# Routing each tile of tokens as its logits come, and loading two ring slots of the opening round in halves

## What was changed

The routing works tile by tile (`route_group`, `route_expert`): tile 0 and most of tile 1 before the last tile's logits, with the members counted in two parts. The first gather's list uses a selection of its own for the first two experts (`choose_first`), and the selection for all experts moves behind the low part of x. The exponentials of the combine weights stand behind the copies of `ple` on ScalarE and their sums in `place_weights`; one product of `ple` stands ahead of the last count, three ahead of the turn of x, and the last tile's two are formed side by side behind it. TensorE picks all slots before unit 2 and turns the weights before unit 3. In round 0, slots 4 and 5 are loaded for round 1 in two halves, each as soon as its own unit is done.

```diff
--- before.py
+++ after.py
@@ -253,6 +253,11 @@
         at += TILES * NE
         slot_no = win_flat[:, at:at + HALF // 2].bitcast(BF16)
         ext_flat = ext[:, :, :].rearrange("p g n -> p (g n)")
+
+        first_sel = spacer[:, 0:TILES * HALF].bitcast(BF16).rearrange("p (a s) -> p a s", s=HALF)
+        first_place = spacer[:, TILES * HALF:TILES * HALF + 2 * TILES].bitcast(BF16).rearrange(
+            "p (a d) -> p a d", d=2)
+        group_top = win_flat[:, 1152:1152 + 8 * TILES].rearrange("p (t n) -> p t n", t=TILES)
         taken = [432]
 
@@ -308,6 +313,7 @@
         wo_in = [sem(f"w_out_in{c}") for c in range(2)]
         gvb_in, bd_in = sem("gvb_in"), sem("bd_in")
         ple_in, last_in = sem("w_ple_in"), sem("last_half_in")
+        odd_in = {s: sem(f"odd_half_in{s}") for s in (4, 5)}
         raw_in = [sem(f"raw_in{s}") for s in range(RING)]
         second_in = sem("second_in")
@@ -461,6 +467,17 @@
                         sp.dma_start(ring[:, slot, :], src).then_inc(raw_in[slot], 16)
 
 
+            def load_halves(n, i, slots):
+
+                cut = UBLOCKS * BLOCK
+                for slot in slots:
+                    kind, of_b = ((0, 0), (1, 0), (2, -1), (0, 1), (1, 1), (2, 0))[slot]
+                    src = expert_w[kind][i * 2 + of_b]
+                    sp.wait_ge(unit_done, (n - 1) * UNITS + 2 * slot + 1)
+                    sp.dma_start(ring[:, slot, 0:cut], src[:, 0:cut]).then_inc(raw_in[slot], 16)
+                    sp.wait_ge(unit_done, (n - 1) * UNITS + 2 * slot + 2)
+                    sp.dma_start(ring[:, slot, cut:], src[:, cut:]).then_inc(odd_in[slot], 16)
+
             def store_mixer():
                 sp.wait_ge(hst_f, 2)
                 sp.dma_start(new_pool_prompt[0, 0], hp_out).then_inc(hst_out, 16)
@@ -502,7 +519,8 @@
                     sp.wait_ge(x_gath, 16)
                     sp.dma_start(second[:, :], expert_w[0][2]).then_inc(second_in, 16)
                     load_slots(n + 1, 2, (0,))
-                    load_slots(n + 1, 1, (1, 3, 4, 5))
+                    load_slots(n + 1, 1, (1, 3))
+                    load_halves(n + 1, 1, (4, 5))
                     load_slots(n + 2, 2, (1, 2))
                 else:
@@ -856,8 +874,7 @@
 
                 pe.wait_ge(nT_f, 3 + t + 1)
                 pe.wait_ge(rt_g, 1)
-                if t == TILES - 1:
-                    pe.wait_ge(lg_f, t)
+                need(pe, lg_f, t)
                 for k in range(KC):
                     last = mm(ps[0:ROWS[t], LOGIT_ROWS, t * (NG + NE):(t + 1) * (NG + NE)],
@@ -876,25 +893,36 @@
                     pe.wait_ge(ple_in, 16)
                     pe.wait_ge(nT_f, 6)
                     pe.wait_ge(half_f, 1)
-                need(pe, ple_f, n - 1 if n > 3 else 0)
                 for k in range(2):
                     done = mm(ps[0:ROWS[t], ple_bank[n], :], pT[:, k, t * P:t * P + ROWS[t]],
                               w_ple_sb[:, k, half * BLOCK:(half + 1) * BLOCK], start=k == 0, stop=k == 1)
                 done.then_inc(ple_s, 1)
 
-            for n in range(3):
-                ple_product(n)
-
-            pe.wait_ge(memb_s, 1)
+            def ple_last_product():
+
+                t = TILES - 1
+                pe.wait_ge(ple_f, 2 * t)
+                for k in range(2):
+                    for half in range(2):
+                        done = mm(ps[at_half(t, half), ple_bank[2 * t + half], :], pT[:, k, t * P:t * P + NS],
+                                  w_ple_sb[:, k, half * BLOCK:(half + 1) * BLOCK], start=k == 0, stop=k == 1)
+                done.then_inc(ple_s, 2)
+
+            def count_members(t):
+
+                for c in range(min(t + 1, TILES)):
+                    last = mm(ps[:, PLACES, t * NE:(t + 1) * NE], before if c == t else ones_b, memb[:, c, :],
+                              start=c == 0, stop=c == min(t, TILES - 1))
+                return last
+
             pe.wait_ge(const_s, 4)
-            for t in range(TILES):
-                for c in range(t + 1):
-                    mm(ps[:, PLACES, t * NE:(t + 1) * NE], before if c == t else ones_b, memb[:, c, :],
-                       start=c == 0, stop=c == t)
-            for c in range(TILES):
-                last = mm(ps[:, PLACES, TILES * NE:(TILES + 1) * NE], ones_b, memb[:, c, :],
-                          start=c == 0, stop=c == TILES - 1)
-            last.then_inc(pos_s, 1)
+            pe.wait_ge(memb_s, TILES - 1)
+            count_members(0)
+            count_members(1)
+            ple_product(0)
+            pe.wait_ge(memb_s, TILES)
+            count_members(2)
+            count_members(TILES).then_inc(pos_s, 1)
 
             def pick_slots(q, n):
@@ -902,9 +930,11 @@
                 pe.wait_ge(sel_r, 2 * q + n + 1)
                 for i in range(pairs_n):
                     for t in range(TILES):
-                        both = sel[:, t, 2 * i:2 * i + 2, :].rearrange("p e s -> p (e s)")
-                        last = mm(ps[:, bank, 3 * i:3 * i + 3], both, tok[:, t, :],
-                                  start=t == 0, stop=t == TILES - 1)
+                        both = sel[:, t, 2 * i:2 * i + 2, :]
+                        if isinstance(q, int) and n == 0:
+                            both = first_sel[:, 2 * t:2 * t + 2, :]
+                        last = mm(ps[:, bank, 3 * i:3 * i + 2 + n], both.rearrange("p e s -> p (e s)"),
+                                  tok[:, t, 0:2 + n], start=t == 0, stop=t == TILES - 1)
                 last.then_inc(idx_s, 1)
 
@@ -965,6 +995,8 @@
                         pe.wait_ge(hr_ready, x + 1)
                         need(pe, y_added, x)
                     if isinstance(n, int) and n == 0 and u == 2:
+                        pick_slots(q, 1)
+                    if isinstance(n, int) and n == 0 and u == 3:
                         turn_weights()
                     if first and u == 6:
                         pe.wait_ge(gu_copied, 2 * x + 1)
@@ -977,13 +1009,14 @@
             def one_pass(q):
                 pick_slots(q, 0)
                 if isinstance(q, int):
-                    ple_product(3)
-                    ple_product(4)
+                    for n in range(1, 4):
+                        ple_product(n)
                     pe.wait_ge(most_r, 1)
                 turn_x(q * ROUNDS)
-                pick_slots(q, 1)
                 if isinstance(q, int):
-                    ple_product(5)
+                    ple_last_product()
+                else:
+                    pick_slots(q, 1)
                 pe.wait_ge(pads, 1)
                 busiest = over_rounds(pe, q, step)
@@ -1127,15 +1160,18 @@
             act.wait_ge(hg_row_s, 1)
             act.wait_ge(rinv_s, 1)
             acti(hn_row[t], hn_row[t], ACT.Copy, scale=stat[0:r, 11, t:t + 1]).then_inc(normed, 1)
-            act.wait_ge(ex_in, 1)
-            acti(grp_w[:, :, :], grp_x[:, :, :], ACT.Exp).then_inc(ge_s, 1)
-            act.wait_ge(ex2_in, 1)
-            acti(e_2[:, :, :], m_t[:, :, :], ACT.Exp).then_inc(e2_s, 1)
+
+            def weight_exponents():
+
...
+                act.wait_ge(ex2_in, 1)
+                acti(e_2[:, :, :], m_t[:, :, :], ACT.Exp).then_inc(e2_s, 1)
 
             def copy_ple(n):
                 t, half = n // 2, n % 2
                 act.wait_ge(ple_s, n + 1)
-                acti(ple[0:ROWS[t], t, half * BLOCK:(half + 1) * BLOCK], ps[0:ROWS[t], ple_bank[n], :],
+                acti(ple[0:ROWS[t], t, half * BLOCK:(half + 1) * BLOCK], ps[at_half(t, half), ple_bank[n], :],
                      ACT.Copy).then_inc(ple_f, 1)
 
@@ -1175,6 +1211,8 @@
                         act.wait_ge(raw_in[u // 2], (q * PAIRS + i) * 16 + (0 if other_place else 16))
                 elif last:
                     act.wait_ge(last_in, q * 16 + 16)
+                elif isinstance(n, int) and n == 1 and u // 2 in odd_in:
+                    act.wait_ge(odd_in[u // 2], 16)
                 if u == 6 and isinstance(n, int) and n == 0:
                     act.wait_ge(ple_s, 2 * TILES)
@@ -1213,16 +1251,17 @@
                     act.wait_ge(lg_s, TILES)
                     high(0)
                     copy_ple(0)
+                    high(1)
                     copy_ple(1)
-                    high(1)
+                    high(2)
                     copy_ple(2)
                     copy_ple(3)
-                    high(2)
-                    copy_ple(4)
                     act.wait_ge(pads, 1)
                     high_x(n)
                     high(3)
+                    copy_ple(4)
                     copy_ple(5)
+                    weight_exponents()
                     high(6)
                     act.wait_ge(rows_r, 2)
                     act.wait_ge(comb_s, 1)
@@ -1483,14 +1522,48 @@
                 out, src = turned(t, ROWS[t], hn_bank[t])
                 V.tensor_copy(out, src).then_inc(nT_f, 1)
 
-            def read_logits(t):
+            lg, le = lg_all[:, :, 0:NG], lg_all[:, :, NG:NG + NE]
+
```

(178 more changed lines are left out.)

## What the kernel has to compute

```python
def hier_moe(x, w_rg, b_rg, w_re, b_re, w_eg, w_eu, w_ed):
    g_logits = (x @ w_rg + b_rg).astype(jnp.float32)
    g_prob = jax.nn.softmax(g_logits, axis=-1)
    _, g_idx = lax.top_k(g_logits, 1)                      # 1 of 4 groups
    e_logits = (x @ w_re + b_re).astype(jnp.float32).reshape(N, N_EXPERT_GROUPS, EXPERTS_PER_GROUP)
    e_sel = jnp.take_along_axis(e_logits, g_idx[:, :, None], axis=1)[:, 0]
    e_val, e_idx = lax.top_k(e_sel, TOP_K_INNER)           # 2 of its 8 experts
    e_w = jax.nn.softmax(e_val, axis=-1) * jnp.take_along_axis(g_prob, g_idx, axis=1)
    flat = g_idx * EXPERTS_PER_GROUP + e_idx
    combine = jnp.sum(jax.nn.one_hot(flat, N_EXPERTS, dtype=jnp.float32) * e_w[..., None], axis=1)
    for e in range(N_EXPERTS):                             # 32 experts, 1024 -> 512 -> 1024
        h = jax.nn.silu(x @ w_eg[e]) * (x @ w_eu[e])
        out = out + combine[:, e:e + 1] * (h @ w_ed[e]).astype(jnp.float32)
    return out.astype(x.dtype)

# decoder_layer, behind the mixer:
    h = x + jnp.concatenate([pool_out, gmlp_out], axis=-1) @ w_out
    hn = rmsnorm(h, g_ffn).reshape(B * L, D)
    h = h + hier_moe(hn, ...).reshape(B, L, D)
    gate = jax.nn.sigmoid((rmsnorm(h, g_ple) @ w_ple_gate).astype(jnp.float32))
    h = h + ((p @ w_ple).astype(jnp.float32) * gate).astype(h.dtype)
```

## The kernel as it stood

| | before |
|---|---|
| time, median of 3 | 671.9 us |
| profiled execution, its own time | 671.71 us |
| its span | 669.5 us |
| TensorE busy | 645.4 us (96%) |
| VectorE busy | 548.2 us (82%) |
| ScalarE busy | 480.4 us (72%) |
| GpSimd busy | 143.1 us (21%) |
| moved by DMA | 237.71 MB, mean 355 GB/s |
| mean granted TensorE clock | 0.995 |

### One profiled run, no edit

One profiled execution on the slowest core, in us unless ns is written; L12 is line 12 of the kernel. 1 busy time (PEld: TensorE's weight loads), 2 busy tenths in 40 slices (PEclk: granted clock), 3 DMA queues, 4 the chain that ended last, 5 costly groups with the idle time before them and its releaser, 6 DMA issues.

```text
span 669.5 us, 8763 instructions
## 1 busy us (share of the span) xinstructions
PE 645.4 (96%) x2861; PEld 450.2 (67%) x2861; DVE 548.2 (82%) x580; ACT 480.4 (72%) x458; POOL 143.1 (21%) x149
## 2 busy tenths in 40 slices
PE   9999999799999999999999999999999999998995
PEld 4567544376777787777778777777777777775342
DVE  3258123679999999999999999999899998998644
ACT  3210201659989898898989898988899898984443
POOL 4000000313151331314144141413223131311000
PEclk9999999899999999999999999999999999999998
DMA  9987933579899999999999999999999999998301
GB/s 295 388 290 290 397 136 140 173 296 364 326 390 427 428 429 427 428 428 426 428 425 430 426 428 428 426 430 426 431 424 428 425 428 429 428 379 295 133 17 63
DMA packets 32337, 237.71 MB, mean 355 GB/s; under 512 B 8924, under 2 KB 10268, under 8 KB 19509
## 3 DMA queue, kind: packets, MB, share of 16 engines
q1 hardware_dynamic: 26589, 231.33, 84.7%
q0 software_dynamic: 4624, 5.08, 2.2%
q10 hardware_dynamic: 1104, 1.05, 0.5%
HBM read 233.14 MB, written 14.17 MB: 369 GB/s over the span
## 4 chain that ended last, share of the span: by engine, by line
PE 67%; DMA 13%; DVE 9%; issue 5%; ACT 4%; DVEq 0%; POOL 0%; ACTq 0%; POOLq 0%; SPq 0%
PE ps L934 14%; PE ps L935 14%; DMA ring<-in_w_eu_dram 9%; PE ps L937 7%; DVE ring_low L1655 6%; PE ps L948 5%; PE ps L845 5%; PE ps L1046 5%; ACT hi L1182 3%; DMA ring<-in_w_eg_dram 3%; PE ps L712 3%; PE ps L751 3%; PE ps L758 3%; PE ps L745 3%; PE ps L881 1%
## 5 line engine op out<-in xcount | busy, mean ns | idle before, releaser
L1655 DVE TENSOR_TENSOR ring_low<-ring,hi 128x1536 fp32r<-128x1536 f32 (+1 forms) x189 | 373.6, 2016 | 15.4 <-ACT hi L1182 14.5
L1182 ACT ACTIVATE hi<-ring 128x1536 fp32r<-128x1536 f32 (+1 forms) x189 | 315.1, 1700 | 28.6 <-DMA ring<-in_w_eg_dram 8.6
L934 PE MATMUL ps<-hi,xr 128*128 128x512 f32 x444 | 194.5, 438 | 1.2 <-DVE ring_low L1655 1.2
L935 PE MATMUL ps<-ring_low,xr 128*128 128x512 f32 x441 | 172.9, 392 | 0.0
L653 POOL DMA_INDIRECT moe_rows<-yo,cur x30 | 57.5, 1915 | 293.7 <-DVE yo L1635 293.7
L934 PEld LDWEIGHTS ps<-hi,xr 128*128 128x128 f32 x444 | 83.4, 188 | 30.6 <-issue 10.9
L935 PEld LDWEIGHTS ps<-ring_low,xr 128*128 128x128 f32 x441 | 83.1, 188 | 26.3 <-issue 10.5
L934 PE MATMUL ps<-hi,hr 128*128 128x512 f32 x224 | 94.3, 421 | 6.7 <-DVE hr L1666 5.6
L935 PE MATMUL ps<-ring_low,hr 128*128 128x512 f32 x224 | 87.8, 392 | 0.0
L1190 ACT ACTIVATE gu<-ps 128x512 f32<-128x512 f32 x64 | 70.6, 1103 | 3.8 <-PE ps L937 3.8
L948 PEld LDWEIGHTS ps<-fold,gu 128*128 128x128 f32 x512 | 61.0, 192 | 12.1 <-ACT gu L1190 7.7
(11 more groups left out here) (246 smaller groups left out, 549.2 us busy)
## 6 DMA issues: line engine op xcount, KB each, us to landing
ring<-in_w_eu_dram SPq DMA_DIRECT2D x32, 2048.0 KB, 18.4
ring<-in_w_eg_dram SPq DMA_DIRECT2D x31, 2048.0 KB, 17.2
ring<-in_w_ed_dram SPq DMA_DIRECT2D x31, 2048.0 KB, 17.7
ring<-in_w_in_dram SPq DMA_DIRECT2D x2, 2048.0 KB, 17.9
ring<-in_w_out_dram SPq DMA_DIRECT2D x2, 2048.0 KB, 22.4
ring<-in_w_ple_gate_dram SPq DMA_DIRECT2D x2, 2048.0 KB, 9.9
moe_rows<-xg SPq DMA_DIRECT2D x1, 2560.0 KB, 8.6
more_rows<-xg SPq DMA_DIRECT2D x1, 2560.0 KB, 15.3
```

Source lines behind the costliest of these rows:

```text
L934: mm(out, parts, hi(n, u)[:, cut], start=begin, stop=False)
L935: done = mm(out, parts, lo(n, u)[:, cut], start=False, stop=end)
L1182: acti(hi(n, u), raw(n, u)[:, 0:split(u)], ACT.Copy).then_inc(hi_ready, counted(u, first, last))
L1655: V.tensor_tensor(lo(n, u), raw(n, u)[:, 0:split(u)], hi(n, u).bitcast(F32), ALU.subtract).then_inc(lo_ready, counted(u, first, last))
```

## Expected

The prediction took the weight stream to bound the kernel from about 176 us; some 3.9 us of earlier start, mostly given back, left 0.7 us gained: 671.9 - 0.7, about 671.2 us, range 669.0 to 672.8.

## Measured

The kernel needs nearly the same time, 0.42% more.

| | before | changed |
|---|---|---|
| time, median of 9 runs each | 671.96 us | 674.87 us (673.17 to 675.88) |
| ratio to before | | 1.0042, 95% interval 1.0033 to 1.0051 |
| profiled execution, its own time | 671.71 us | 675.33 us |
| its span | 669.5 us | 673.1 us |
| mean granted TensorE clock | 0.995 | 0.988 |

The change makes the kernel 2.9 us slower. The forecast was 671.2 us, with 669.0 to 672.8 as its range.

The account below looks back on a forecast made before the run.

Parts of the forecast that it names:

- The frame: Opening of the kernel: VectorE, full from 149.85 us, waits through a copy at 147.43 for unit 3 of round 0.
- The head start: Routing to unit 0: shorter routing starts unit 0 at 133.3 to 134.3 us instead of 137.73, some 3.9 us earlier.
- VectorE's row of work behind the low part of x: Full selection 3.5, two low parts 4.0, row lists 1.05, weights with sums 2.2 us, ending at 144 to 145.
- the price of TensorE's work: TensorE turns the weights (0.6 us) ahead of unit 3 (2.3 us), which ends at 146.9 to 147.9 against 147.4.
- The sum: Whole kernel: 671.9 less the 0.7 us gained at unit 3, about 671.2 us; half loads given nothing.
- the way to the other side: Three ple products before x's turn at 0.85 us a matmul: x 2 us later, 673.4 us; slower by over 0.2%: 0.17.
- The gain of 0.7 us: End of unit 3 of round 0: the forecast's middle, taken nearer to the early end of 146.9 to 147.9 us.
- The half loads: Round 0 weight loads: issue 1 MB each earlier, but ahead of the hole at 173 us, which only grows; given nothing.

## Review

### Why the prediction was wrong

**The main cause.** The change leaves TensorE idle in such places that its clock is at the lower level in two stretches of the opening, about 118 to 128 us and 145 to 149 us, and the measured loss hangs on that. With these gaps filled by matmuls that compute nothing, and the change's own work in its own order, the kernel took 671.6 us in place of 674.9. The ratio to before went from 1.0042 (1.0033 to 1.0051) to 0.9993 (0.9983 to 1.0003). Filling the gap ahead of the turn (the transpose) of the combine weights alone gave 673.4 us, filling those around the last logits alone 672.6 us. Holding the clock up is not the only way to take the loss back: with VectorE's full selection put ahead of the low part of x the kernel took 672.2 us, ratio 1.0005 (0.9996 to 1.0013), and both falls of the clock were still in its trace. The lower clock delays a chain, x and then the weights on VectorE, that the change had made long; either the clock or the order gives most of the 2.9 us back.

**Where the time is lost in the trace.** A unit is half of a weight matrix, and a round has twelve. In the first fall TensorE forms three products of ple, between the first pick of slots and the turn of x. They took 7.36 us; with the gaps filled they took 5.40. Not all of that is passed on, because TensorE then stood idle for 1.34 us until the gathered rows came: from the start of the last logits to that of unit 0 it was 17.00 us, and 15.45 with the gaps filled, so 1.55 us. In the second fall stands unit 3 of round 0. It took 3.78 us, and 2.51 with the clock held up: 1.27 us, and the turn ahead of it took 0.2 us less. Together that is 3.0 us. Between the start of the last logits and VectorE's low part of unit 7 the changed kernel took 34.48 us, with the gaps filled 31.53, and the kernel before 31.18. So of the 3.3 us that it lost there against before, 2.95 come back with the clock. The granted clock fell behind short idle times: TensorE had stood idle for 1.45 and 0.78 us around the last tile's turn and logits in the one case and for 2.81 us ahead of the turned weights in the other. The Trainium skill, "TensorE: Matmul & The Clock Gate", section "What's actually happening", states that the clock has two states, 1.2 and 2.4 GHz, and that the moment of its rise differs between runs of one kernel. By that rule, the trace agrees on the levels (0.50 and 1.00, and matmuls of 0.63 against 0.39 us). On the second the Trainium skill speaks of the first rise, at the start of steady work; here a later one differed too: with the same work up to there the clock was back at 123.3 us in one execution and at 128.3 in another. The spread of the kernels whose gaps are filled only in part (670.5 to 674.9 us with one filling, 671.5 to 674.2 with the selection moved) goes with such differences, though no run holds the moment of the rise fixed.

**What the kernel before would do with its clock held up was not run.** It has a stretch at the lower clock too, 3.4 us long from 119.9 us. Its first three products of ple took 7.11 us there, and the members of the experts, ready near 124.6 us, were counted only behind them, at 126.67. An estimate from these numbers and the 5.40 us of three products at the full clock is that the fall cost it up to 1.7 us. So the 0.9993 sets a change with the clock held up beside a kernel with one short fall, and between two kernels with the clock held up the order of the change may well lose.

**The frame was right.** The forecast held that everything hangs on when unit 3 of round 0 ends, by way of a copy on ScalarE and the high part of unit 7, since VectorE is full from there and the weight stream behind it. In nine kernels with a trace, the time of the profiled execution less the start of unit 7's low part is always 521.9 to 523.1 us:

| kernel | unit 7's low part starts | profiled execution | difference |
|---|---|---|---|
| before | 149.85 | 671.71 | 521.86 |
| changed | 152.25 | 675.33 | 523.08 |
| turn of the weights moved behind unit 3 | 148.50 | 670.52 | 522.02 |
| wait ahead of the turn filled | 151.14 | 673.46 | 522.32 |
| slots loaded whole | 152.53 | 675.27 | 522.74 |
| selection ahead of the low part of x | 150.58 | 673.28 | 522.70 |
| gaps around the last logits filled | 152.45 | 674.86 | 522.41 |
| both filled | 149.60 | 671.64 | 522.04 |
| turn moved, and filled | 147.78 | 669.97 | 522.19 |

The largest difference is that of the changed kernel: 1.2 us of its loss in the trace come behind unit 7, and the opening does not account for them.

**The head start and its loss were read in the right places.** The forecast said that unit 0 would start at 133.3 to 134.3 us; it started at 134.77 (before 137.73). It said that VectorE's row of work behind the low part of x would give this back, with the weights placed at 144 to 145; the turn of them began at 145.26. That the order matters is shown: with VectorE's full selection (3.5 us) put into the 3.6 us in which it stood idle, the turn came at 143.92 and the kernel took 672.2 us, at a low clock all the same in 118 to 128 us and with 3.68 us for unit 3. With the clock held up the change as it stands gains nothing over the kernel before (0.9993, an interval with 1 in it), although unit 0 starts 4.2 us earlier (133.52). VectorE has the weights placed 11.5 us behind the start of the low part of x (132.40 to 143.95), where it was 4.9 us before (135.90 to 140.77), and TensorE turns them ahead of unit 3. With the turn moved behind unit 3 and the gaps filled the kernel took 670.45 us, ratio 0.9978 (0.9967 to 0.9989).

**The step that failed** is the price of TensorE's work. The sum took three products at 0.43 us a matmul and unit 3 at 2.3 us, both at the full clock, so that unit 3 was to end at 146.9 to 147.9; it ended at 149.81. They took 7.36 and 3.78 us. With the gaps filled, and so at the clock that was assumed, unit 3 ended at 147.14. The lower clock was named only as the way to the other side, at 673.4 us and with 0.17 for slower, and only for the three products; the kernel took 1.5 us more than even that. That the new wait of nearly 3 us ahead of unit 3 would bring a second fall was in no term, though the wait followed from the forecast's own numbers: unit 2 done at about 141, the weights placed at 144 to 145. The gain of 0.7 us does not follow from the sum either: unit 3 was at 147.4 before, so 146.9 to 147.9 is 0.5 gained to 0.5 lost, with nothing gained in the middle.

**The half loads** were given nothing, and they are worth nothing: with slots 4 and 5 loaded whole the kernel took 675.3 us, ratio 1.0045 (1.0032 to 1.0058) beside 1.0042. They land ahead of a hole in the weight stream that ends with a transfer issued behind unit 3 of round 1, at 174.00 us before and 176.42 after.

**What stays open.** With the turn of the weights moved behind unit 3 and nothing filled, two profiled executions took 670.5 us, and five of the other six about 674 to 675 us. With the gaps filled too it took 670.45 us with 669.6 to 671.5 in eleven of twelve runs. This fits a clock that falls for longer in the long executions, but no trace of one was had, so it is argued and not shown. The first fall is the likelier place: in both traces it lasts 3.4 us, and in the four kernels with the same work up to there that were traced at 673.3 to 675.3 us it lasts 10.2 us. It was short where the last logits began at 118.6 us or later and long where they began at 117.8 to 118.0, which no run set on purpose.

### What to carry to other kernels

When a change moves work of TensorE apart, list the idle gaps that it leaves and price what stands behind each at both clock levels; a wait that costs nothing by itself costs 1.3 to 1.6 us here by what it does to the work behind it. A chain that is brought forward is worth only what its slowest follower on each engine lets through: follow it to the first operation from which an engine is full without a break, and take the difference there. If a change loses and a clock below 1.00 stands in the stretches, fill the gaps with idle matmuls as an experiment before undoing anything: it shows what the clock costs while the order of the work stays. Fill the same gaps in the kernel that you compare with, too, or its own fall stands in the ratio.

### What was not expected of the hardware

The clock fell behind gaps as short as 1.45 and 0.78 us with work of 1.1 us between them, and how long it stayed down differed much for the same gaps. Before the change it was back at 123.3 us; in the changed kernel at 128.3 us; and in the kernel with the turn moved, whose work up to 125 us is the same as the changed kernel's but reached the last logits 0.9 us later, at 123.3 us. So the work alone does not set how long the clock stays down. Executions of one kernel lie 4 to 5 us apart (670.5 to 675.45 with the turn moved, 670.5 to 674.5 with the wait ahead of the turn filled), where neither of the two kernels compared at first spreads over more than 2.8; that the clock makes this spread is not shown.
